# Two transformer blocks on one core: waits of TensorE in the second block's layers rearranged

**Profile.** How to read it: one execution, slowest core, us unless ns; L and a number is a source line. 1 busy time by engine, 2 the same in 40 slices (tenths; PEclk the granted TensorE clock), 3 DMA queues, 4 the chain that set the end, 5 groups by cost and what they waited for, 6 DMA issues and landing times.

```text
span 2393.5 us, 26618 instructions
## 1 busy us (share of the span) xinstructions
PE 2196.9 (92%) x11048; PEld 1577.9 (66%) x11048; DVE 979.8 (41%) x1557; ACT 607.9 (25%) x977; POOL 36.8 (2%) x82
## 2 busy tenths in 40 slices
PE   5999999999997989999988789999799988899997
PEld 3667778746785779879988653334499877533343
DVE  3333332536433256555556631122466456311213
ACT  3111222321212044444542210111235432100110
POOL 0000000100000000000000000000000000000000
PEclk9999999999997999999999989999899999899999
DMA  9555332212220145525424168879254341578892
GB/s 370 233 211 211 151 122 88 88 71 106 106 106 0 71 159 182 188 101 176 140 90 141 48 271 343 340 312 401 93 170 139 107 158 48 235 303 342 327 387 110
DMA packets 53879, 433.48 MB, mean 181 GB/s; under 512 B 7168, under 2 KB 8448, under 8 KB 17536
## 3 DMA queue, kind: packets, MB, share of 16 engines
q1 hardware_dynamic: 49904, 423.35, 46.3%
q10 hardware_dynamic: 3856, 8.42, 1.0%
HBM read 430.71 MB, written 1.05 MB: 180 GB/s over the span
## 4 chain that ended last, share of the span: by engine, by line
PE 57%; issue 36%; DVE 3%; ACT 1%; DVEq 1%; DMA 1%; POOL 1%; POOLq 0%; SPq 0%; ACTq 0%
PE bank L2563 17%; PE bank L3211 9%; PE bank L2556 7%; PE bank L3213 5%; PE bank L3264 5%; PE bank L3266 3%; PE bank L2500 1%; PE bank L3279 1%; PE bank L2707 1%; PE bank L3175 1%; PE bank L2665 1%; DMA ring<-in_early 1%; PE bank L3230 1%; PE bank L3243 1%; PE bank L2677 1%
## 5 line engine op out<-in xcount | busy, mean ns | idle before, releaser
L2563 PE MATMUL bank<-X_HI,ring_lo 128*128 128x256 f32 x1472 | 268.0, 282 | 14.9 <-DVE ring_lo L2001 12.8
L2563 PE MATMUL bank<-HT_HI,W_HI 128*128 128x512 f32 (+1 forms) x704 | 239.6, 340 | 9.4 <-DVE ring_lo L1644 5.1
L2563 PE MATMUL bank<-HT_HI,ring_lo 128*128 128x512 f32 (+1 forms) x704 | 240.6, 342 | 0.0
L2563 PEld LDWEIGHTS bank<-X_HI,ring_lo 128*128 128x128 f32 x1472 | 228.0, 188 | 17.8 <-DVE ring_lo L2001 14.2
L2563 PE MATMUL bank<-HT_LO,W_HI 128*128 128x512 f32 (+1 forms) x704 | 238.5, 339 | 0.0
L2563 PE MATMUL bank<-HT_LO,ring_lo 128*128 128x256 f32 x736 | 207.2, 281 | 0.0
L1058 ACT ACTIVATE W_HI<-ring 128x2048 fp32r<-128x2048 f32 x66 | 126.3, 1914 | 294.2 <-PE bank L2563 229.0
L3211 PE MATMUL bank<-ring,TOKENS 128*128 128x512 f32 x416 | 191.8, 605 | 3.7 <-issue 3.7
L2451 DVE SCALAR_TENSOR_TENSOR tmp<-th,bank 128x256 f32<-128x256 f32 x50 | 21.1, 421 | 411.7 <-ACT th L1434 411.7
L1644 DVE TENSOR_TENSOR ring_lo<-ring,W_HI 128x2048 fp32r<-128x2048 f32 x66 | 151.0, 2289 | 52.2 <-ACT W_HI L1058 52.1
L2001 DVE TENSOR_TENSOR ring_lo<-ring,ring_lo 128x2048 fp32r<-128x2048 f32 (+2 forms) x64 | 142.2, 2231 | 45.0 <-ACT ring_lo L1252 42.7
(11 more groups left out here) (482 smaller groups left out, 3190.0 us busy)
## 6 DMA issues: line engine op xcount, KB each, us to landing
ring<-in_early SPq DMA_DIRECT2D x64, 2048.0 KB, 8.4
ring<-in_l_moe_in SPq DMA_DIRECT2D x38, 2048.0 KB, 12.7
ring<-in_l_dense SPq DMA_DIRECT2D x62, 1024.0 KB, 4.9
ring<-in_l_moe_out SPq DMA_DIRECT2D x12, 2048.0 KB, 11.9
slot<-in_l_moe_in SPq DMA_DIRECT2D x10, 2048.0 KB, 9.4
HT<-in_l_moe_in SPq DMA_DIRECT2D x8, 2048.0 KB, 11.0
slot_xg<-in_l_moe_in SPq DMA_DIRECT2D x8, 2048.0 KB, 11.0
ring<-in_l_moe_out SPq DMA_DIRECT2D x14, 1024.0 KB, 11.4
```

The source lines that it names most:

```text
L2563: last = mm(out, a, b, start=start and n == 0, stop=stop and n == 2)
```

**Old kernel.**

- Time, median of 3 runs: 2393.62 us (2386.3 to 2402.07)
- Profiled execution: time, span: 2395.3 us, 2393.5 us
- TensorE matmul busy: 2196.9 us (92%)
- VectorE busy: 979.8 us (41%)
- ScalarE busy: 607.9 us (25%)
- Mean granted TensorE clock: 0.969

**Computes.**

```python
def token_mixers(x, positions, lam_init, w_in, ..., w_gate, b_gate, w_br_a, w_br_b, w_br_c, w_br_d, w_out):
    h = jnp.einsum('bsd,de->bse', x, w_in)
    ...
    o_a = mla_attention(q_nope, q_rope, k_nope, k_rope, v_a).reshape(b, s_len, A_WIDTH)
    ...
    gates = jax.nn.sigmoid(jnp.einsum('bsd,de->bse', x, w_gate) + b_gate).reshape(b, s_len, N_BRANCH, D_MODEL)
    merged = (gates[:, :, 0] * jnp.einsum('bsw,wd->bsd', o_a, w_br_a)
              + gates[:, :, 1] * jnp.einsum('bsw,wd->bsd', o_b, w_br_b)
              + gates[:, :, 2] * jnp.einsum('bsw,wd->bsd', o_c, w_br_c)
              + gates[:, :, 3] * jnp.einsum('bsw,wd->bsd', o_d, w_br_d))
    return jnp.einsum('bsd,de->bse', merged, w_out)

def second_block(x, ...):
    for l in range(DEPTH_2):
        mix = token_mixers(x, ...)
        x = layer_norm(DN_ALPHA * x + mix, ln1_g[l], ln1_b[l])
        ffn = grouped_moe(x, w_router, router_bias, moe_w1[l], moe_w3[l], moe_w2[l])
        x = layer_norm(DN_ALPHA * x + ffn, ln2_g[l], ln2_b[l])
    return x
```

**Modification.** Bank numbers of several products are exchanged, and within each engine's stream operations are reordered: both gate products of a softmax step stand ahead of the turning of the last outputs; weight subtractions stand ahead of scores; the second half of the output product runs token tile by token tile; the turned tokens are split differently between ScalarE and VectorE; the router chooses the groups first and computes the expert weights after the first part of the placement; at the layer boundary the first tile is normalised earlier and the first product goes feature by feature. The arithmetic stays.

```diff
-        J_MQ = jobs.take(2, 3)
+        J_VTOK = jobs.take(2, 3)
         J_MKV = jobs.take(4, 5)
-        J_VTOK = jobs.take(6, 7)
+        J_MQ = jobs.take(6, 7)
...
-        J_OUT2 = jobs.take(0, 1, 2, 3)
-        J_XT2 = jobs.take(4, 5, 6, 7)
+        J_OUT2 = jobs.take(4, 5, 1, 6)
+        J_XT2 = jobs.take(2, 3, 7, 0)
@@ ScalarE, softmax steps and output product
                     if n < 5:
                         gate(6 + 2 * n)
+                    if n < 5:
+                        gate(7 + 2 * n)
                     if n:
                         half_outputs(n - 1)
-                    if n < 5:
-                        gate(7 + 2 * n)
...
+                rounds(L, DENSE_AT["out", 1])
                 half_outputs(5)
-                rounds(L, DENSE_AT["out", 1], DENSE_AT["out", 2])
...
-                rounds(L, DENSE_AT["out", 3])
+                rounds(L, DENSE_AT["out", 2], DENSE_AT["out", 3])
@@ ScalarE, turned tokens
-                for t in range(2):
-                    se.wait_ge(x_normed, L * 4 + t + 1)
-                    act(X_PARTS[:, 0, t, :], X[:, t, :], ACT.Copy).then_inc(x_rounded, 1)
...
+                for t, i in ((0, 0), (0, 1), (1, 1)):
+                    job = J_XT2[2 * t + i]
                     filled(se, at(L, job))
-                    for k in range(4, KD):
-                        last = act(TOKENS[:, k, t * P:t * P + P], PS[job[0]][:, (k - 4) * P:(k - 3) * P], ACT.Identity,
+                    for k in range(4 * i, 4 * i + 4):
+                        last = act(TOKENS[:, k, t * P:t * P + P], PS[job[0]][:, k % 4 * P:(k % 4 + 1) * P], ACT.Identity,
                                    scale=LN_COLS[:, 0, k:k + 1], bias=LN_COLS[:, 1, k:k + 1])
                     last.then_inc(*free(job))
+                    if i:
+                        act(X_PARTS[:, 0, t, :], X[:, t, :], ACT.Copy).then_inc(x_rounded, 1)
@@ ScalarE, experts
+                    if n == N_HIDDEN and L < LAYERS - 1:
+                        rounds(L + 1, 0, 1)
...
-                    rounds(L + 1, 0, 1)
@@ VectorE, softmax steps
                     outputs(n)
                     if n < 5:
+                        if n < 4:
+                            subtracts(L, 21 + 2 * n)
                         scores(n + 1)
                         if n == 4:
                             gated(0)
-                        if n < 4:
-                            subtracts(L, 21 + 2 * n)
                         weights(n + 1)
-                subtracts(L, DENSE_AT["out", 0])
+                subtracts(L, DENSE_AT["out", 1])
                 gated(2)
-                subtracts(L, DENSE_AT["out", 1])
@@ VectorE, tokens and router (CMP, CMP2: which expert of a group beats which)
                             normalise_tokens(t, 0)
-                            if t == 0:
-                                subtract_rounded(0)
...
+                nc.vector.drain()
+                nc.vector.reduce_max(GROUP, PAIR[:, :, 0:6], X_AXIS)
...
+                ve.drain().then_inc(picks_ready, 1)
                 mine = BIASED.rearrange("p g (j o) -> p g j o", o=1).to_broadcast([P, 16, 4, 4])
                 other = BIASED.rearrange("p g (o i) -> p g o i", o=1).to_broadcast([P, 16, 4, 4])
                 tt(CMP, other, mine, ALU.is_gt)
                 tt(CMP2, other, mine, ALU.is_equal)
...
+                def expert_weights():
+                    tri = col("tri", 0, 16).rearrange("p (o j i) -> p o j i", o=1, j=4).to_broadcast([P, 16, 4, 4])
+                    tt(CMP2, CMP2, tri, ALU.mult)
...
                 for c in (slice(0, BANK), slice(BANK, PLACE_COLS)):
+                    if c.start:
+                        expert_weights()
                     for t in range(2):
                         last = ts(PLACE[:, t, c], IOTA[:, c], SLOT[:, t:t + 1], None, ALU.is_equal)
                     last.then_inc(places_ready, 1)
@@ VectorE, layer boundary
+                    if n == N_HIDDEN and L < LAYERS - 1:
+                        subtracts(L + 1, 0)
...
+                    if (t, half) == (1, 0):
+                        normalise_tokens(0, 1)
...
-                    subtracts(L + 1, 0)
-                    normed_features(J_XT3)
-                    subtracts(L + 1, 1)
+                    normalise_tokens(1, 1)
+                    normed_features(J_XT3, lambda: subtracts(L + 1, 1))
@@ TensorE, layer boundary
-                    for job in J:
-                        taken(job)
...
-                for i in range(2):
-                    tokens_half(outs, "c", i, 416, X_HI, HT_LO, J_C if i else None, x_parts_ready)
+                halves = [split_unit("c", i, 4, 416) for i in range(2)]
+                for k, t in [(k, t) for t in range(2) for k in range(KD)] if L == 0 else [(k, t) for k in range(KD) for t in range(2)]:
+                    x_parts_ready(k, t)
+                    own, (w_hi, w_lo) = slice(t * P, t * P + P), halves[k // 4]
+                    last = three(outs[t], X_HI[:, k, own], HT_LO[:, k, own], w_hi[:, k % 4, :], w_lo[:, k % 4, :],
+                                 k == 0, k == KD - 1, tokens_first=True)
...
@@ TensorE, softmax steps (turn_sb is the turning of the stick-breaking outputs, before ahead of scores(0))
                 scores(0)
+                turn_sb()
                 for n in range(6):
                     if n < 5:
                         gate(1)
                     else:
                         branch(0, (0, 1, 2))
+                    if n < 5:
+                        gate(1)
                     if n:
                         turn_outputs(n - 1)
                     if n < 5:
-                        gate(1)
                         scores(n + 1)
                     else:
                         branch(0, (3,))
                         branch(1, range(4))
+                        branch(2, (0,))
                     outputs(n)
-                branch(2, range(4))
+                branch(2, (1, 2, 3))
@@ TensorE, output product
+                    if half == 0:
+                        for i in range(2):
+                            tokens_half(outs, "out", i, BANK, MERGED2_HI, MERGED2_LO, own if i else None, merged_parts_ready)
+                    else:
+                        halves = [split_unit("out", 2 + i, 4, BANK) for i in range(2)]
+                        for t in range(2):
+                            cut = slice(t * P, t * P + P)
+                            for k in range(KD):
+                                w_hi, w_lo = halves[k // 4]
+                                last = three(outs[t], MERGED2_HI[:, k, cut], MERGED2_LO[:, k, cut], w_hi[:, k % 4, :], w_lo[:, k % 4, :],
+                                             k == 0, k == KD - 1, tokens_first=True)
+                            last.then_inc(*full(own[t]))
```

More of the change, by code:

```diff
@@ L750, in build_program @@
                 if what == "c":
-                    job = J_C[1] if i else None
+                    job = J_C[1]
                 elif what == "v":
@@ L754, in build_program @@
                 elif what == "out":
-                    job = J_OUT2[i] if i % 2 else None
+                    job = (None, J_OUT2[1], J_OUT2[3], J_OUT2[3])[i]
                 elif what == "br":
@@ L1394, in _ @@
                     act(MERGED2_HI[:, 2 * i:2 * i + 2, :], MERGED2[:, 2 * i:2 * i + 2, :], ACT.Copy).then_inc(merged2_rounded, 1)
-                rounds(L, DENSE_AT["out", 3])
+                rounds(L, DENSE_AT["out", 2], DENSE_AT["out", 3])
                 def scaled(dst, job, k, n):
                     evac(dst, job, PS[job[0]][:, 0:n], ACT.Identity, scale=LN_COLS[:, 0, k:k + 1], bias=LN_COLS[:, 1, k:k + 1])
-                for t in range(2):
-                    se.wait_ge(x_normed, L * 4 + t + 1)
-                    act(X_PARTS[:, 0, t, :], X[:, t, :], ACT.Copy).then_inc(x_rounded, 1)
-                    if t == 0:
-                        se.dma_start(IOTA[:, :], io["iota"].partition_broadcast(P)).then_inc(iota_loaded, 16)
-                    job = J_XT2[2 * t + 1]
+                se.wait_ge(x_normed, L * 4 + 1)
+                se.dma_start(IOTA[:, :], io["iota"].partition_broadcast(P)).then_inc(iota_loaded, 16)
+                for t, i in ((0, 0), (0, 1), (1, 1)):
+                    job = J_XT2[2 * t + i]
                     filled(se, at(L, job))
-                    for k in range(4, KD):
-                        last = act(TOKENS[:, k, t * P:t * P + P], PS[job[0]][:, (k - 4) * P:(k - 3) * P], ACT.Identity,
+                    for k in range(4 * i, 4 * i + 4):
+                        last = act(TOKENS[:, k, t * P:t * P + P], PS[job[0]][:, k % 4 * P:(k % 4 + 1) * P], ACT.Identity,
                                    scale=LN_COLS[:, 0, k:k + 1], bias=LN_COLS[:, 1, k:k + 1])
                     last.then_inc(*free(job))
+                    if i:
+                        act(X_PARTS[:, 0, t, :], X[:, t, :], ACT.Copy).then_inc(x_rounded, 1)
```

(84 more changed lines are left out.)

**After the run.** The kernel now needs 1.0% less time.

The changed kernel takes 2367.56 us (median of 4 runs, 2366.14 to 2369.74) against 2390.52 us before in the same comparison. The ratio is 0.9897 with a 95% interval from 0.986 to 0.9935: about 1% faster, as forecast, and the predicted 2368 us is met. The profiled pair differs a little more, 2393.5 against 2362.5 us of span.

The account below looks back on a forecast made before the run. TensorE, busy 92% of the span, bounds the kernel, so only its waits can be saved: 8.6 + 5.5 + 4 + 6 + 3 = 27.1 us, taken as 25. Predicted 2368 us, range 2352 to 2386.

Parts of the forecast that it names:

- tile order: Second half of the output product: done tile by tile, turning, evacuation and routing follow sooner; estimated 3.5 us a layer.
- The router: From normalising the second token tile to the gather: net 4.3 us a layer, 8.6 in two.
- earlier group choice: Router: five comparison-wide operations of 0.42 us and two narrower ones leave the group choice, about 1.8 us.
- The loss in the gather: Operations moved behind the first placement hold up the first bank the gather needs back; about 1 us lost.
- The gates: Softmax steps: subtracting before the scores removes perhaps half of 12.8 us of waits for split weights, 6 us.
- pairing of the gates: Gate order in the softmax steps: itself costs and brings nothing, for turning did not wait.
- strongest way to be slower: Subtraction ahead of the scores delays each softmax step; 46 us lost against 21 gained elsewhere, 2419 us.
- The merging: Output products wait 3.0 us a layer for a bank; in other banks they start with the first merged quarter: 5.5 us.
- The boundary: Between layers: features first, tokens second lets TensorE start once the second weight unit is split; 4 us.
- The small waits: Entry of layer 0 and the stick-breaking turn: removing small waits there gives 3 us.

**Why the prediction was right.**

**The main cause, as forecast: TensorE's waits.** The kernel is bound by TensorE, and 28.7 of the 31.0 us between the two traces are idle time of TensorE in the second block that the change removed. No single part carries it. Measured by stretches of TensorE's work, both layers together, the way from the turning of the normalised tokens through the router to the first expert product gives 8.0 us; the entry (the first layer's first turning and its first two products), the exchanged banks of two early products and the stick-breaking turn 9.9; VectorE's subtraction order in the softmax steps 6.4; the layer boundary 2.9; the merging of the branches with the output product 2.0. With the tile order, the split of the turned tokens and the router put back, the router's stretch grew by 9.1 us; with TensorE's small moves put back (first product, two banks, stick-breaking turn, early branch part), the entry grew by 5.1.

**The router was right** (8.6 us forecast). The forecast gave the tile order 3.5 us a layer and the earlier group choice 1.8, and took off 1 for a bank that the gather gets late. From the start of the turn to the end of the router's product the kernel gained 2.2 and 2.3 us. Ahead of the turn the old kernel also waited 0.8 us in each layer for the first normalised tile, two of the four waits, 10.9 us in all, that the forecast went by; the changed kernel does not, which makes 3.0 and 3.1 of the 3.5. The wait in the first layer of the old kernel:

```profile
1354.93 1.09 PE L3141 MATMUL bank<-ident,X 128*128 128x128 f32 x8 [0.82 <-DVE X L2273]
```

The stretches above count this wait with the merging. Counted with the router, the router gives 9.6 us and the merging 0.4. The group choice gave 1.9 us a layer (the forecast's own terms, five operations of 0.42 us and two narrower ones, come to more than its 1.8). The loss in the gather did not come: it lost 0.3 us at most.

**The gates were right in cause, and in size partly by luck** (6 us forecast, 6.4 measured). The forecast put the gain on the subtraction ahead of the scores and nothing on the pairing of the gates. With the pairing undone alone the five steps lengthened by 0.5 us a layer and the kernel took 2363.6 us; with the subtraction order undone alone they lengthened by 8.0 and 6.7 us. The forecast had perhaps half of the 12.8 us of waits for split weights go. All of them went, but 5.0 us came back on ScalarE, and 1.5 us went to a low clock in one step of the second layer (0.91). VectorE now subtracts first, so the softmax's exponentials start 2.2 us later and hold ScalarE up; with the subtractions put back behind the scores these waits on ScalarE do not occur. The timeline of the changed kernel in a step of the first layer:

```profile
1220.10 0.50 ACT L1351 ACTIVATE X<-X,neg 128x256 f32<-128x256 f32 x1
...
1220.59 0.82 ACT L1322 ACTIVATE arena<-bank,arena 128x256 f32<-128x256 f32 x2
1221.31 1.91 ACT L1252 ACTIVATE ring_lo<-ring 128x2048 fp32r<-128x2048 f32 x1
1223.11 0.83 ACT L1322 ACTIVATE arena<-bank,arena 128x256 f32<-128x256 f32 x2
...
1223.99 1.13 PE L3052 MATMUL bank<-arena 128*128 128x256 f32 x4 [1.23 <-ACT arena L1322]
```

The last exponential ends at 1220.6, the first gate is emptied, a weight unit rounded (1.91 us), and only at 1223.9 is the second gate's bank free for the last scores. A wait of 2.2 us on VectorE became one of 1.2 us on ScalarE in two steps of a layer; in a third step a wait of 1.9 us went without one in return. The forecast's strongest way to be slower was this delay, at 46 us; what came of it is the 5.0 us, a ninth.

**The merging failed.** The forecast was that in other banks the output product starts with the first merged quarter, 5.5 us in two layers; the stretch gained 2.0, of which 1.6 are the wait ahead of the turn told above. The step that failed is that nothing else of the change would touch that wait. The change also pulls one part of the third branch, 3.5 us of TensorE work, ahead of the last softmax outputs. This fills a wait of 1.5 us there. But VectorE waits for the turned probabilities of those last outputs before it gates and merges, and it gets them later; its wait for them in the changed kernel, then with that branch part alone put back:

```profile
1294.19 0.69 DVE L2193 COPY tmp<-bank 128x512 f32<-128x512 f32 x1 [3.00 <-PE bank L3069]
```

```profile
1286.12 0.69 DVE L2193 COPY tmp<-bank 128x512 f32<-128x512 f32 x1 [1.28 <-PE bank L3069]
```

Counted from the last scores of the first layer, the first merged tile is ready 1.7 us later in the changed kernel, and TensorE is through with the branches 1.3 us sooner. So it waits for the merged tiles, 2.3 us and in the second layer 1.9. Behind this wait the clock fell; the changed kernel in steps of 1 us (stretch, us, busy time of PE, PEld, DVE, ACT and POOL, granted clock as a share of full speed, DMA share, GB/s):

```profile
1318.00:1319.00 1.00, 1.00 (x6) 0.63 (x4) 0.91 (x3) 0.16 (x1) 0.00 (x0) 0.95 1.00 426
1319.00:1320.00 1.00, 0.84 (x2) 0.50 (x2) 1.00 (x2) 0.47 (x1) 0.00 (x0) 0.50 0.41 172
1320.00:1321.00 1.00, 1.00 (x4) 0.76 (x3) 0.91 (x3) 0.18 (x1) 0.00 (x0) 0.50 0.00 0
1321.00:1322.00 1.00, 1.00 (x4) 0.81 (x3) 0.90 (x2) 1.00 (x2) 0.00 (x0) 0.50 0.00 0
1322.00:1323.00 1.00, 1.00 (x5) 0.78 (x5) 0.18 (x1) 1.00 (x1) 0.00 (x0) 0.84 0.00 0
```

TensorE runs at 1.2 GHz for over 3 us, and the output product takes 23.9 us where it takes 22.2 at full clock. With that branch part alone put back, wait and low clock vanished, the stretch fell from 74.7 and 74.3 to 72.0 us, and the kernel took 2358.4 us (its interval to before, 0.983 to 0.9903, overlaps the changed kernel's, so the stretch decides). The wait is the branch part's doing; the clock does not follow each time. With the subtractions put back behind the scores, the second layer's output product waited 1.9 us too and ran at 1.00, in 22.6 us. Without the early branch part the stretch gains 3.5 us a layer against before, 0.8 of it ahead of the turn; the other 2.7, 5.4 in two layers, are what the forecast had wanted. Of its cause, the banks, half is shown: with them put back too, a wait of 1.4 us returned where the old kernel had 2.9.

**The boundary was 1 us short** (4 us forecast, 2.9 measured). The forecast had TensorE start the second layer's first product once the second weight unit is split, by going through the features first, and so it does. With that order put back, together with the other small moves, the wait ahead of the product was 9.4 us instead of 5.8 and the boundary took 47.5 us instead of 44.0: the order gives 3.5 us. But 47.5 is 0.6 more than the 46.9 of the old kernel. The rest of what the change does at the boundary, on VectorE and ScalarE, thus costs 0.6 us there on balance, a term that the forecast did not have; no run puts that rest back alone.

**The small waits were mis-sized**, 3 us forecast and 9.9 measured. The entry of the first layer alone gave 5.0, the two exchanged banks 2.8, the stick-breaking turn 2.0. The banks had no term in the forecast. At the entry there was a wait of 2.25 us to remove ahead of the first product; what follows it was not counted. The entry in the kernel before, then after:

```profile
1052.50:1070.30 17.80, 13.86 (x65) 13.18 (x66) 10.28 (x16) 6.62 (x10) 0.98 (x3) 0.81 0.41 141
```

```profile
1051.20:1064.00 12.80, 11.08 (x64) 10.79 (x65) 9.54 (x16) 6.53 (x11) 0.98 (x3) 1.00 0.40 134
```

Without the wait this stretch runs at a granted clock of 1.00 instead of 0.81, so as much again is saved. Putting the old order back restored 0.81 and the 5 us, and in the five other traces without the wait the first product ran at 1.00.

**That the total came out is partly luck.** The small waits were 7 us too little and the merging 3.5 too much, so the terms add up to 27.1 us where the same stretches measure 29.2; 2 us were then taken off for waits elsewhere. The medians of the two kernels differ by 23.0 us and the profiled pair by 31.0, so the 25 of the forecast is confirmed no closer than that.

**What to carry to other kernels.**

When one engine is bound and its order is fixed, list its waits with their releasers and price each removal from its own stretch, and then ask what the moved work was hiding: a product pulled ahead to fill 1.5 us opened a wait of 2 us, and a slow clock, later. The Trainium skill (Perfetto Trace Analysis, section Optimization Strategy) says to find the gaps of the most-contended engine and the semaphore behind each; the traces here agree, since VectorE, busy for 41% of the span, set most of the waits, and its order alone moved 8.0 us in one layer's softmax steps. Compare traces by stretch and not by span, for untouched parts differ between executions.

**What was not expected.**

- A short wait of TensorE can cost twice. After waits of 2.3 us (output product) and 2.25 us (entry) the granted clock fell to 0.50 for some us, and each cost 1.7 to 2.5 us more; yet after 2.9 us of waiting ahead of the same output product in the kernel before, the clock stayed at 1.00. The same wait of 1.5 us ahead of the last outputs stands in four traces, twice in each; behind one of these eight the clock fell to 0.50, behind seven it stayed at 1.00. What decides was not settled here.
- The first block, the same code in all traces, reached its end at 1044.8 us in one, 1045.0 in another and 1051.1 to 1053.3 in the rest. Differences of 6 us between single executions say nothing about the change.
